# Layer boundaries of a five-block float32 network: context products between the sums of squares, weights split a step ahead, latent norms behind another product

## The edit

At a boundary, the context passes of the last six tiles, which ran in one piece, now stand in the loop over `k` that sums the squares of the new main columns: tiles 1 and 2 in its first step, 3, 4 and 5 in its steps 1, 3 and 5. The matmuls of `zeros` in that loop are left out for `k` up to 4. In the next loop, which normalises the main columns, weights are prepared at every even `k` where a slot is free, and their low part is staged one `k` later; the extra call of `ahead` at `k == 1` is gone. In an mla layer the product `ev_kr` stands ahead of the first latent norm, and the second latent norm behind the first gate tile. The last mla layer may use the six slots for six tiles more, until its gates are through. The two small filter networks of the hyena layer start six tiles of products later.

```diff
--- before.py
+++ after.py
@@ -313,8 +313,11 @@
 
     def ahead(top):
 
-        while wt["made"] <= top and (wt["made"] in plain or any(x[0] < NS or wt["made"] < wt["six"] for x in slots)):
+        while wt["made"] <= top and room(wt["made"]):
             prepare()
+
+    def room(m):
+        return m in plain or any(x[0] < NS or m < wt["six"] for x in slots)
 
     def prepare(lows=True):
         m = wt["made"]
@@ -969,8 +972,6 @@
         bx = root(NC_, T)
         stage("rstd", [root_of(NC_, T, bx)])
         banks.drop(*bx)
-        for i in range(1, 6):
-            rest(i)
         idle = banks.take()
 
         def new(k, a, b):
@@ -980,12 +981,16 @@
             return t
         bx, lows, taken = [banks.take()], [], deque()
         for k in range(KD):
-            for i in {0: (0, 1), 1: (2,), 3: (3,), 5: (4,), 7: (5,)}.get(k, ()):
+            for i in {0: (0,), 1: (1, 2), 3: (3,), 5: (4,), 7: (5,)}.get(k, ()):
                 taken.append(out_take(q, 2 + i, last.ctx_tiles[i], att_end, ja))
-            sum_new(k, NC_, T, bx, new(k, NC_, T))
+            t = new(k, NC_, T)
+            for i in {0: (1, 2), 1: (3,), 3: (4,), 5: (5,)}.get(k, ()):
+                rest(i)
+            sum_new(k, NC_, T, bx, t)
             if k not in (3, 5):
                 out_square(*taken.popleft(), sums)
-            stage("zeros", idle, 2 if k < KD - 1 else 5)
+            if k > 4:
+                stage("zeros", idle, 2 if k < KD - 1 else 5)
             if k in (2, 4):
                 lows.append(wt["made"])
                 prepare(False)
@@ -1000,6 +1005,7 @@
         banks.drop(*bx, *bc)
         for m in lows:
             stage("weights_lo", m)
+        lows = []
         at = {0: (COEF[:, c + 8:c + 16], MODC[:, c0:c0 + 8], (pe, last.ctx_tiles[5])), NC_: (COEF[:, c:c + 8], MODX[:, c0:c0 + 8], (pe, last.main_tiles[5]))}
 
         def norm(a, b, k, t):
@@ -1016,12 +1022,18 @@
             norm(NC_, T, k, t)
             square = new(k, 0, NC_)
             norm_2(NC_, T, k, t)
+            for m in lows:
+                stage("weights_lo", m)
+            lows = []
+            if k % 2 == 0 and room(wt["made"]):
+                lows.append(wt["made"])
+                prepare(False)
             for i in range(3):
                 first.main(i, k)
             sum_new(k, 0, NC_, bc, square)
-            if k == 1:
-                ahead(min(wt["at"] // 8 + 2, wt["limit"]))
         tmps.drop(R)
+        for m in lows:
+            stage("weights_lo", m)
         h_done[l] = {a: (dve, ("H", (10 + l, a), KD - 1)) for a in (0, NC_)}
         for k in range(KD):
             stage("park", l, k, 0, NC_, [(dve, ("xn", q, k, 0))])
@@ -1172,9 +1184,8 @@
         play(tile_stages(KD, H, tH, gr, cq(3)))
         for c in (4, 5):
             play(tile_stages(KD, H, tH, SEGS, cq(c)))
+        play(tile_stages(KD, H, tH, SEGS, ev_kr))
         latent_norm(0, 4, gr, 512, col("gq", 4 * j, 4))
-        play(tile_stages(KD, H, tH, SEGS, ev_kr))
-        latent_norm(4, 2, SEGS, 256, col("gkv", 2 * j, 2))
         box = {}
 
         def gate(c):
@@ -1184,6 +1195,8 @@
             return evac
         for c in range(8):
             play(tile_stages(KD, H, tH, gr, gate(c)))
+            if c == 0:
+                latent_norm(4, 2, SEGS, 256, col("gkv", 2 * j, 2))
         hlast = (pe, box["g"])
         for k in range(7):
             a = gr[0][0] if k < 4 else 0
@@ -1191,7 +1204,8 @@
         align()
         tq = [(dve, ("half", l, k)) for k in range(4)]
         tk = [(dve, ("half", l, 4 + k)) for k in range(2)]
-        free = [(dve, ("half", l, 6)), *att_free]
+        wt["six"] = 0
+        free = [(dve, ("half", l, 6)), *att_free, *[(pe, ("w", m)) for m in slot_of if slot_of[m][0] >= NS]]
         ptr = Ring(4)
         att = Attend(ptr)
         vb, qrb, qn, kn = Ring(2), Ring(2), Ring(2), Ring(2)
@@ -1410,7 +1424,7 @@
         tH = two_in(before, l, conv)
         att_free = [*att_free, *tail_weights[l]]
         stage("fw_in", att_free)
-        nets = {6: network(NC_, T, att_free), 12: network(0, NC_, att_free)}
+        nets = {12: network(NC_, T, att_free), 18: network(0, NC_, att_free)}
         while fill:
             pump()
         for base in range(6, 24, 6):
@@ -1590,8 +1604,7 @@
 
     def enter_3(gr, cq):
         first = Two(3, 3, KD, H, *normed(3)[:2], False)
-        cross(before, 3, first, cq, 0)
-        wt["six"] = 0
+        cross(before, 3, first, cq, 6)
         return normed(3)[2], None
     before = mla(3, 1, enter_3, False, tail(2))
     layer_out(3, *before)
```

## What the kernel has to compute

```python
def rmsnorm(x, g):
    xf = x.astype(jnp.float32)
    y = xf * lax.rsqrt(jnp.mean(xf * xf, axis=-1, keepdims=True) + NORM_EPS)
    return (y * g.astype(jnp.float32)).astype(x.dtype)
...
    for layer in range(DEPTH_2):
...
        hx = rmsnorm(x, g_pre[layer]) * (1.0 + scale_x) + shift_x
        hc = rmsnorm(ctx, g_pre[layer]) * (1.0 + scale_c) + shift_c
        if kind == 0:
            yx, yc = mla_mixer(hx, hc, ...)      # swa_mixer, hyena_mixer for the others
...
        x = x + gate_x * rmsnorm(yx, g_post[layer])
        if with_ctx_out:
            ctx = ctx + gate_c * rmsnorm(yc, g_post[layer])
...
def mla_mixer(hx, hc, w_in, g_q, w_q, g_kv, w_kv, w_out, with_ctx_out):
...
    cq_x, ckv_x, kr_x, gate_x = jnp.split(hx @ w_in, split_at, axis=-1)
    q_x = (rmsnorm(cq_x, g_q) @ w_q)             # 4 tiles of 128 latent features
    kv  = (rmsnorm(ckv_x, g_kv) @ w_kv)          # 2 tiles of 128 latent features
```

## The kernel as it stood

| | |
|---|---|
| median of 3 runs | 3346.15 us (3343.6 to 3356.36) |
| the profiled execution | 3348.9 us, span 3347.0 us |
| PE busy | 3056.0 us, 91% of the span |
| DVE busy | 1839.2 us, 55% |
| ACT busy | 1190.0 us, 36% |
| the chain that ended last | PE 80%, DVE 10%, ACT 7%, issue 2% |
| mean granted TensorE clock | 0.959 |

### One profiled run, no edit

The page is one execution under the profiler, slowest core; times in us unless marked ns, Lnnn a source line. Parts: engine busy times, 40 slices in busy tenths (PEclk is TensorE's granted clock), DMA queues, the critical chain, the costliest instruction groups (busy, mean ns, idle before and its releaser), DMA issues.

```text
span 3347.0 us, 36240 instructions
## 1 busy us (share of the span) xinstructions
PE 3056.0 (91%) x14554; PEld 2404.2 (72%) x14554; DVE 1839.2 (55%) x3248; ACT 1190.0 (36%) x2079; POOL 94.1 (3%) x176
## 2 busy tenths in 40 slices
PE   7999989999999999989898988989998887989997
PEld 6767658778886787768786766868865556767776
DVE  5546678787674564444545455464436667434444
ACT  4233242332224433444344444443221111444433
POOL 0000000100001000000000000020000000000000
PEclk9999989999999999999989999989999998999999
DMA  5222226645553220003210000332321211211002
GB/s 221 100 83 81 71 79 211 214 151 170 170 176 128 95 95 13 13 1 121 75 38 19 13 1 1 117 102 94 110 90 40 60 49 61 97 57 64 20 1 88
DMA packets 102881, 283.53 MB, mean 85 GB/s; under 512 B 16759, under 2 KB 34456, under 8 KB 102457
## 3 DMA queue, kind: packets, MB, share of 16 engines
q1 hardware_dynamic: 91448, 243.80, 22.0%
q0 software_dynamic: 9392, 32.48, 2.6%
q10 hardware_dynamic: 1872, 4.93, 0.4%
HBM read 257.05 MB, written 24.12 MB: 84 GB/s over the span
## 4 chain that ended last, share of the span: by engine, by line
PE 80%; DVE 10%; ACT 7%; issue 2%; ACTq 0%; DMA 0%; POOL 0%; SPq 0%; DVEq 0%; POOLq 0%
PE ps L1626 18%; PE ps L1627 18%; PE ps L1628 18%; PE ps L1847 6%; PE ps L1659 3%; PE ps L1834 2%; PE ps L1905 2%; PE ps L1879 2%; PE ps L1921 1%; ACT pt L2180 1%; PE ps L1803 1%; PE ps L1759 1%; PE ps L1868 1%; ACT tmp L2006 1%; DVE tmp L2349 1%
## 5 line engine op out<-in xcount | busy, mean ns | idle before, releaser
L1626 PE MATMUL ps<-hh,whi 128*128 128x512 f32 (+1 forms) x2448 | 928.9, 379 | 44.7 <-DVE hl L2356 25.8
L1628 PE MATMUL ps<-hh,wlo 128*128 128x512 f32 (+1 forms) x2448 | 884.9, 361 | 0.0
L1627 PE MATMUL ps<-hl,whi 128*128 128x512 f32 (+1 forms) x2448 | 884.7, 361 | 0.0
L1626 PEld LDWEIGHTS ps<-hh,whi 128*128 128x128 f32 x2448 | 467.1, 191 | 150.9 <-DVE hl L2356 33.4
L1627 PEld LDWEIGHTS ps<-hl,whi 128*128 128x128 f32 x2448 | 468.1, 191 | 91.1 <-issue 19.4
L1628 PEld LDWEIGHTS ps<-hh,wlo 128*128 128x128 f32 x2448 | 465.7, 190 | 73.3
L2365 DVE TENSOR_TENSOR wlo<-raw,whi 128x1024 fp32r<-128x1024 f32 x252 | 307.9, 1223 | 251.9 <-ACT whi L1983 251.1
L1983 ACT ACTIVATE whi<-raw 128x1024 fp32r<-128x1024 f32 x252 | 266.0, 1057 | 328.8 <-PE ps L1628 304.3
L1847 PE MATMUL ps<-pt,v 128*128 128x256 f32 x768 | 224.8, 416 | 15.8 <-ACT pt L2180 15.8
L2180 ACT ACTIVATE pt<-ps 128x512 f32<-128x512 f32 (+1 forms) x200 | 110.3, 580 | 334.9 <-PE ps L1834 334.6
L1847 PEld LDWEIGHTS ps<-pt,v 128*128 128x128 f32 x768 | 136.0, 198 | 59.6 <-ACT pt L2180 32.4
(11 more groups left out here) (357 smaller groups left out, 4683.5 us busy)
## 6 DMA issues: line engine op xcount, KB each, us to landing
raw<-in_wall SPq DMA_DIRECT2D x261, 512.0 KB, 4.0
mb<-in_wmod SPq DMA_DIRECT2D x128, 512.0 KB, 3.6
xb<-xpark SPq DMA_DIRECT2D x24, 384.0 KB, 4.7
xpark<-F POOLq DMA_DIRECT2D x32, 256.0 KB, 2.3
upark<-tmp POOLq DMA_DIRECT2D x18, 384.0 KB, 2.7
u<-upark SPq DMA_DIRECT2D x24, 256.0 KB, 3.0
early<-in_wm SPq DMA_DIRECT2D x8, 512.0 KB, 5.8
early<-in_wmod POOLq DMA_DIRECT2D x8, 512.0 KB, 6.9
```

What stands on the lines that cost most here:

```text
L1626: e.matmul(out, L[0], R[0], start=start, stop=False)
L1627: e.matmul(out, L[0], R[1], start=False, stop=False)
L1628: return e.matmul(out, L[1], R[0], start=False, stop=stop)
```

## Timing with the edit

Faster: a run takes 1.4% less time than it did.

The changed kernel takes 3298.73 us (median of 4 runs, 3294.2 to 3316.48), the kernel before 3349.72 us over its 4 runs. The ratio is 0.9857 (95% interval 0.9814 to 0.9901), so the change made the kernel 1.4% faster. The forecast was 3312 us with a low end of 3300, so the median lies 1.3 us under the range. The profiled execution took 3295.2 us, with a span of 3293.4 us.

The account below looks back on a forecast made before the run. The prediction took PE, busy 91% of the span, to bound the kernel. Its five terms summed to 39 us; with 5 us taken off, it forecast 3312 us, between 3300 and 3328 us.

Parts of the forecast that it names:

- idle matmuls are PE's own time, and context passes only change places: Squares' loop at three boundaries: ten idle matmuls go at each, at most 0.26 us apiece, 2.6 us a boundary, 8 us in all.
- waits for the low part of a weight end: First two boundaries: weights prepared at even steps end PE's waits for a low part, 4.9 us at the second; 8 us.
- six slots cure the last boundary: Last boundary: six slots bring PE's wait for normalised activations from 14.2 us down to 5.0 us, a gain of 9 us.
- the second latent norm's wait vanishes: Each mla layer: PE's wait of about 3.8 us while ACT squares tiles vanishes behind a gate tile, twice, 7.5 us.
- the filter network's wait of 6.7 us is one for inputs that come late: Hyena layer: the filter network stops PE for 6.7 us, probably for its inputs; started six tiles later, it finds them there.
- 5 us were taken off: Deduction from the sum: DVE carries one weight more where PE waits for it, and part of a wait can return; 5 us.
- The strongest way to the other side: Each boundary: DVE and ACT, fed later and loaded with early weights, hold PE up about 12 us; the kernel takes 3350 us.

## Afterwards

### Why the prediction was right in direction and fell short in size, and where its steps missed

**The main cause.** The kernel became faster mostly because the splitting of weights no longer holds up PE, directly or through DVE, at the layer boundaries. Putting the old preparation of weights back cost 22.9 us of the 51.8 us that the changed stretches gained (10.4, 9.7 and 2.8 us at the three boundaries); putting back the limit of three weight slots at the last boundary alone cost 8.9 us, and the early start of the filter network alone 10.0 us. The first two may overlap at the last boundary, so they are not simply added: behind the squares its whole gain, latent norms included, was 15.1 us. The Trainium skill, page "PSUM — Partial Sum Buffer", section "Engine vs sequencer instructions", says that the queues of ScalarE and VectorE are strict FIFO. The traces agree: in the kernel with the old preparation put back the weight tile that PE needed was copied at 1628.58 us, behind the eight context norms in ACT's order, and PE waited 3.6 us for it.

**That idle matmuls are PE's own time, and context passes only change places (forecast: 8 us).** The size was near, 3.14 us at each of three boundaries or 9.4 us, but by luck: the mechanism was wrong. With the context passes in one piece and the idle matmuls left out the squares took 26.86 us, as long as before (26.87), and PE stood waiting for squares where it had multiplied zeros. The idle matmuls filled a wait that was there anyway. The alternation removes it: ACT, which had stood still for 8.6 us for want of a free temporary, waits 0.2 us for one, and PE is busy throughout. No run kept the idle matmuls in the new order; since PE has no idle time there, they would probably stand in its time again, so the gain takes both edits. The mistake was to read a filler's duration as a saving without asking what PE would wait for next.

**That waits for the low part of a weight end (forecast: 8 us).** Right in its mechanism, and too small. PE's waits of 3.7 us at the first boundary and 4.9 at the second are gone, but the new preparation was worth 10.4 and 9.7 us at these boundaries and 2.8 at the last. The term counted only the wait that the view of waits names. Two costs stood beside it: DVE, held 0.74 us by every low part staged right behind its copy, was 0.83 us slower for each tile, and PE ran slower behind the waits (with the old preparation put back, the granted clock was 0.71 in the 10 us from the end of the first boundary's wait, where it is 1.00 in the changed kernel). With the same tiles prepared early and only the low part staged at once, the boundaries lost 4.6, 4.0 and 5.4 us. So at the first two boundaries a little over half of the gain (5.8 and 5.7 us) is from the earlier tiles and the rest from the low part one step later.

**That six slots cure the last boundary (forecast: 9 us).** With three slots put back it was 8.9 us longer. That with three slots the weights come late, DVE waits for them and PE for DVE was forecast rightly, but that the number fits is in part luck. PE's wait for the normalised tiles was to fall from 14.2 to 5.0 us, and it fell to 8.6; with three slots put back it was 14.4, so it is 5.8 of the 8.9 us. Some 3 us more go with the clock, which no term had: PE was busy in this stretch for 130.1 us with three slots put back and for 127.0 with six, at granted clocks of 0.97 and 0.99. In the kernel before the clock was lower still, 0.83 in the 40 us behind the context sum (2910 to 2950 us) against 0.95 in the norm loop after (2876 to 2912).

**That the second latent norm's wait vanishes (forecast: 7.5 us for two layers).** Too high. In the first mla layer, where nothing else changed, the stretch became 2.4 us shorter. In the last layer, at most 6.2 us are left for it (154.48 before, 148.26 with all of the change but the slots), and these include the new preparation. The wait did not vanish but was split: in the first mla layer 3.8 us for the second norm's squares became 1.1 us ahead of the first norm's sums and 1.7 us ahead of the second's. The product moved ahead of the first norm ends in 2.4 us of ACT copies for its rotation, and now the first norm's squares stand behind these.

**That the filter network's wait of 6.7 us is one for inputs that come late (forecast: 6.7 us).** Right, and too small: with the early start put back alone the stretch was 10.0 us longer. The wait itself is 6.75 us; PE's matmul began 2.18 us after POOL had issued the load of the network's weights. The rest came with slower matmuls: in that kernel the granted clock was 0.74 in the 10 us around the wait and 0.74 in the next ten (a mean of the 1.2 and the 2.4 GHz level), and at the same place of the changed kernel it was 1.00 throughout. The granted clock was low at other waits too: in the kernel before it was 0.50 from 2222 to 2228 us, where the second boundary's wait of 4.9 us ends. The Trainium skill, page "TensorE: Matmul & The Clock Gate", section "Part 1: The HAM clock gate", says that an idle TensorE falls to 1.2 GHz and is released by activity. The trace agrees: the matmul behind that wait took 0.79 us, against 0.39 us for the same form in a busy stretch.

**The sum.** The terms came to 39 us, and 5 us were taken off for one more weight tile on DVE. The changed stretches gained 51.8 us. Taking something off was the wrong way: four of the five terms counted PE's idle time alone, while the longest waits took slow matmuls with them, and DVE's stops behind ACT, 0.83 us a tile, were named but given no size. The strongest way to the other side, ACT and DVE holding PE up by 12 us at each boundary, did not come: in the new squares' loop PE is busy for all of its 23.7 us. One such thing did come at the first boundary, from a side that nobody had looked at: the new order left the list of free PSUM banks in another state, so that the first scores of the attention claimed the banks of a product just made. PE waited 3.7 us there, and its idle matmuls took 5.62 us instead of 3.88. With the list turned by four places this wait was gone and the stretch 1.6 us shorter, with a new wait of 0.8 us in it; with the context passes in one piece, where the 17 idle matmuls started without a wait too, it was 2.9 us shorter. So at least 1.6 us, and perhaps nearly all, of what the alternation gave at this boundary (3.1 us) was lost again, and the boundary's whole gain was 8.3 us where the second, without the network, had 12.9.

What stays open: why the granted clock at the last boundary was lower with the passes in one piece (0.83 against 0.96 in the first 38 us, and the stretch 2.3 us longer), which part of the last layer's gain is the latent norms' own, and whether the last layer's attention, 4.6 us shorter at a granted clock of 0.99 against 0.97, owes this to the change.

### What to carry to other kernels

Before counting a filler's time as a saving, find what the engine would wait for without it; here taking out ten idle matmuls alone gave nothing, and taking them out with useful work spread between the sums gave 3.1 us. An instruction staged right behind its producer on another engine makes an in-order engine stand still: stage it one step later, and prepare what the next stage needs before a long run of other work enters the same queues. A wait of PE is worth more than its idle time where the granted clock falls with it (10.0 us for 6.75 here), and a change of order moves the allocation of buffers far away, so look at the next claim of a fixed bank.

### What the runs showed that was not expected

- A stretch of attention with the same instructions in every kernel had two lengths, 314.2 to 314.5 us and 320.6 to 320.8 us, with granted clocks of 0.99 and 0.96 and PE busy for 285.0 and 291.4 us. What chooses between them no run here shows.
- Outside such stretches the times repeat closely: the squares' loop took 23.72 or 23.73 us in all 18 places of the six kernels with this order, so that a difference of 1 us in such a stretch can be read from one profile.
